# Running maxima of the recurrent gates spread by DMA in place of matmuls, in a two-block transformer kernel

## The edit

The matmul that spreads a row of `gA` is gone in both layers, with its PSUM bank's use (the bank counter still steps, so later products keep their banks) and the small VectorE copy that freed it. ScalarE issues eight DMAs per layer behind the last output gate, each reading one row of `gA` and writing it to 128 partitions of `turned`; `arg` reads its operand there. In layer 0 these rows fill the whole of `turned`, so VectorE makes the four token differences of the layer's input anew during the attention (`turn_again`, after the work of jobs 4 to 7), and TensorE waits for them ahead of `merge1`. In layer 1 the differences lie in another buffer and are kept. The wait for the preceding head's weights, formerly ahead of the bank-freeing copy, stands ahead of the second `arg`.

```diff
@@ -68,6 +68,7 @@
 TAPS_AT = [[2, 3, 4, 2, 3, 3, 4, 3], [0, 3, 2, 3, 3, 2, 3, 3]]
 KEY_TAPS_AT = [[0, 1, 1, 0], [0, 1, 1, 1]]
 DIFF_NORM_AT = [10, 12]
+TURNS_AT = [4, 5, 6, 7]
 RING = 4
 FIRST_WEIGHTS = 8
 SLOT = 2048
@@ -469,14 +470,14 @@
         plan.take_units(f"gateT{l}", 2)
         for h in range(HEADS):
             plan.take_units(f"qk{l}.{h}", QT)
-            plan.take_units(f"A{l}.{h}.0", 1)
+            plan.bank_at += 1
             if h >= 2:
                 plan.take_units(f"hT{l}.{h - 2}", 2)
             if h in (1, 2):
                 value_unit((HEADS - 1) * QT + 2 * h - 1)
             if h:
                 plan.take_units(f"pv{l}.{h - 1}.1", nq)
-            plan.take_units(f"A{l}.{h}.1", 1)
+            plan.bank_at += 1
             if h in (0, 1):
                 value_unit((HEADS - 1) * QT + 2 * h)
             else:
@@ -809,6 +810,11 @@
 
         proj_mix = region_b[:, 0:2 * NT]
 
+        def running_max(l, h, d):
+
+            w = NT if l < DEPTH - 1 else SEQ
+            return turned_t[:, (2 * h + d) * w:(2 * h + d + 1) * w]
+
         def o_turned(h):
             return triple(region_b, 3072, KD // 2, h)
 
@@ -878,6 +884,7 @@
         gains_ready, resa_ready = sem("gains_ready"), sem("resa_ready")
         gsums_made, gsums_used = sem("gsums_made"), sem("gsums_used")
         unit_ready, first_x = sem("unit_ready"), sem("first_x")
+        maxima_landed = [sem(f"maxima{h}_landed") for h in range(HEADS)]
         qk_pair, swap_landed = sem("qk_pair"), [sem(f"swap{i}_landed") for i in range(2)]
         pre_sq, pre_sum, mix_scaled, hnorm2_ready = sem("pre_sq"), sem("pre_sum"), sem("mix_scaled"), sem("hnorm2_ready")
         isums_made, isums_used, conv_gated, osig_ready, aq_copied = (sem(n) for n in (
@@ -1230,13 +1237,6 @@
                                                   start=x == 0, stop=x == len(parts) - 1)
                         mm.then_inc(bank_full[u.bank], 1)
 
-                def running_max(h, d):
-                    u = plan.units[f"A{l}.{h}.{d}"][0]
-                    begin(u)
-                    row = 32 * d + h
-                    nc.tensor.matmul(bank[u.bank][:, 0:NT - c0], ident[:, row:row + 1].to_broadcast([P, P]),
-                                     gA[:, c0:NT], start=True, stop=True).then_inc(bank_full[u.bank], 1)
-
                 def turn_head(h):
                     pe.wait_ge(hnorm_ready, T.next(hnorm_ready))
                     for f, u in enumerate(plan.units[f"hT{l}.{h}"]):
@@ -1254,14 +1254,12 @@
                             mm = nc.tensor.matmul(bank[u.bank][:, 0:NT - t0], kT[:, 2 * h + f, j * P:(j + 1) * P],
                                                   qs[:, 2 * h + f, t0 - q0:NT - q0], start=f == 0, stop=f == 1)
                         mm.then_inc(bank_full[u.bank], 1)
-                    running_max(h, 0)
                     if h >= 2:
                         turn_head(h - 2)
                     if h in (1, 2):
                         value_tile(l, HEADS - 1, 2 * h - 1)
                     if h:
                         weights_of(h - 1, 1)
-                    running_max(h, 1)
                     if h in (0, 1):
                         value_tile(l, HEADS - 1, 2 * h)
                     else:
@@ -1447,8 +1445,11 @@
 
             def merge1(l, c0, in_pair):
 
+                full = c0 == 0
                 h, w = (NT - c0) // 2, NT - c0
                 for j in range(KD // 2):
+                    if j == 0 and full:
+                        pe.wait_ge(turned1_ready, T.next(turned1_ready, 4))
                     in_pair(f"ga{l}", j, IN_PAIRS + j)
                     b = plan.blocks[f"ap{l}"][j // 2]
                     if j == 0:
@@ -2014,6 +2015,15 @@
             def pre_square(p):
                 a_(sq2[:, 2 * p:2 * p + 2, :], res[:, 2 * p:2 * p + 2, X0:NT], ACT.Square).then_inc(pre_sq, 1)
 
+            def spread_maxima(l, c0):
+
+                act.wait_ge(gate_am, l + 1)
+                for h in range(HEADS):
+                    for d in range(2):
+                        row = 32 * d + h
+                        nc.scalar.dma_start(running_max(l, h, d), gA[row:row + 1, c0:NT].unsqueeze(1).to_broadcast([1, P, NT - c0])
+                                            ).then_inc(maxima_landed[h], 16)
+
             def value_copy(l, n):
                 u = plan.units[f"v{l}"][n]
                 full_bank(u)
@@ -2252,6 +2262,7 @@
                     chunk_step(l, WITH_OUTPUT_GATES, j)
                 chunk_step(l, WITH_OUTPUT_GATES, 4)
                 out_gate(3)
+                spread_maxima(l, c0)
                 table(EXP_LN)
                 act.wait_ge(v_room, A.next(v_room))
                 for n in range((HEADS - 1) * QT):
@@ -2680,15 +2691,14 @@
                 def weights_of(h, d):
                     ps = pieces(d, full)
                     cols = piece_columns(ps)
-                    u = plan.units[f"A{l}.{h}.{d}"][0]
-                    full_bank(u)
+                    top = running_max(l, h, d)
                     row = 32 * d + h
                     mask = cst("maskf" if d == 0 else "maskb", NT)
 
                     def arg(x):
                         j, t0, m, mc = ps[x]
                         dst = warg[:, (args[0] + x) % 2, 0:m * P]
-                        ins = v.scalar_tensor_tensor(dst, bank[u.bank][:, t0 * P - c0:(t0 + m) * P - c0],
+                        ins = v.scalar_tensor_tensor(dst, top[:, t0 * P - c0:(t0 + m) * P - c0],
                                                      aT[:, j * P + row:j * P + row + 1], mask[:, mc:mc + m * P],
                                                      ALU.subtract, ALU.add)
                         ins.then_inc(warg_ready, 1)
@@ -2704,11 +2714,13 @@
 
                             ins.then_inc(pw_ready, 1)
                             V.sent(pw_ready)
-                            dve.wait_ge(pw_ready, V.at(pw_ready, V.made["pw_ready"]))
-                            v.tensor_copy(mark, one).then_inc(bank_free[u.bank], 1)
 
                     emptied(dve, plan.units[f"qk{l}.{h}"][-1])
+                    if d == 0:
+                        dve.wait_ge(maxima_landed[h], 16 * 2 * (l + 1))
                     arg(0)
+                    if l or h or d:
+                        dve.wait_ge(pw_ready, V.at(pw_ready, V.made["pw_ready"]))
                     arg(1)
                     for x in range(len(ps)):
                         weigh(x)
@@ -2848,7 +2860,21 @@
                         gate_last_head()
                     if n >= 1 and n % 2 == 0:
                         store(n // 2 - 1)
+                    if l < DEPTH - 1 and n in TURNS_AT:
+                        turn_again(TURNS_AT.index(n))
                 store(len(jobs) // 2 - 1)
+
+            def turn_again(i):
+
+                k, q = KD // 2, 2 * P
+                t1, t2, t4, t3 = in_turned(0, True)
+                b11, b12 = hn[:, 0:k, 0:q], hn[:, 0:k, q:NT]
+                b21, b22 = hn[:, k:KD, 0:q], hn[:, k:KD, q:NT]
+                if i:
+                    dve.wait_ge(turned1_ready, V.made["turned1_ready"])
+                dst, x, y = [(t1, b12, b11), (t2, b22, t1), (t3, b22, b12), (t4, b21, t2)][i]
+                v.tensor_tensor(dst, x, y, ALU.subtract).then_inc(turned1_ready, 1)
+                V.sent(turned1_ready)
 
             def conv_norm(l, c0):
```

## The computation

```python
def step(carry, inp):
    c_mat, n_vec, m = carry
    qc, kc, vc, li, lf = inp
    cum = jnp.cumsum(lf, axis=-1)
    d_mat = jnp.where(lower, cum[..., :, None] - cum[..., None, :] + li[..., None, :], -jnp.inf)
    inter = cum + m[..., None]
    m_t = jnp.maximum(inter, jnp.max(d_mat, axis=-1))
    w_intra = jnp.exp(d_mat - m_t[..., None])
    ...
    s = jnp.einsum("bhtd,bhsd->bhts", qc, kc) * w_intra
    num = w_inter[..., None] * jnp.einsum("bhtd,bhde->bhte", qc, c_mat) + jnp.einsum("bhts,bhse->bhte", s, vc)
    ...
# then, per layer: per-head norm, output gate, attention branch, gated merge of three branches, feed-forward
```

## The kernel as it stood

| | us |
|---|---|
| measured time (median of 3) | 3324.45 |
| span of the profiled execution | 3321.8 |
| TensorE busy (PE) | 3276.7 (99%) |
| VectorE busy (DVE) | 2172.1 (65%) |
| ScalarE busy (ACT) | 676.7 (20%) |
| chain that ended last, PE's share | 94% |
| DMA engines' share of the span taken by weights (queue q1) | 37.6% |
| DVE `arg` (L2691), 128x512, one | 0.751 |
| DVE `weigh` (L2699), 128x512, SBUF operands only, one | 0.692 |
| DVE copy that frees the maximum's bank (L2708), one | 0.15 |
| DVE sum of 128x1024 in SBUF (L2857), one | 1.22 |
| issue of one DMA on SyncE's queue | 0.33 |
| one 1024 KB weight transfer, issue to landing | 4.8 |

### Its profile

The page is one execution under the profiler, slowest core; times in us unless marked ns, Lnnn a source line. Parts: engine busy times, 40 slices in busy tenths (PEclk is TensorE's granted clock), DMA queues, the critical chain, the costliest instruction groups (busy, mean ns, idle before and its releaser), DMA issues.

```text
span 3321.8 us, 54977 instructions
## 1 busy us (share of the span) xinstructions
PE 3276.7 (99%) x22922; PEld 2946.6 (89%) x22922; DVE 2172.1 (65%) x4373; ACT 676.7 (20%) x1659; POOL 187.3 (6%) x140
## 2 busy tenths in 40 slices
PE   8999999999999999999999999999999999999999
PEld 6888755888888889878999999988999999988999
DVE  3588654466664167764789785766586886665685
ACT  2101442112221021242122111124211212032211
POOL 0000000005443400000000000000000000000000
PEclk9999999999999999999999999999999999999999
DMA  6243001223223443413554445633444444633443
GB/s 243 78 178 127 26 26 64 101 89 127 89 89 109 146 155 140 177 39 123 183 183 167 166 171 178 178 130 115 151 168 166 165 171 157 191 127 127 153 166 127
DMA packets 67543, 453.80 MB, mean 137 GB/s; under 512 B 7520, under 2 KB 12000, under 8 KB 15200
## 3 DMA queue, kind: packets, MB, share of 16 engines
q1 hardware_dynamic: 66528, 446.09, 37.6%
q10 hardware_dynamic: 768, 4.20, 0.7%
HBM read 445.02 MB, written 1.05 MB: 134 GB/s over the span
## 4 chain that ended last, share of the span: by engine, by line
PE 94%; DVE 3%; ACT 2%; DMA 1%; issue 0%; SPq 0%; DVEq 0%; ACTq 0%
PE bank L1399 68%; PE bank L1076 12%; PE bank L1199 3%; PE bank L1739 3%; PE bank L1229 1%; PE bank L1141 1%; PE bank L1254 1%; PE bank L1126 1%; PE bank L1796 1%; PE bank L1344 1%; DMA weight_ring<-w_ada 0%; PE bank L1576 0%; PE bank L1322 0%; PE bank L1836 0%; PE bank L1663 0%
## 5 line engine op out<-in xcount | busy, mean ns | idle before, releaser
L1399 PE MATMUL bank<-normed,weight_ring 128*128 128x128 f32 (+1 forms) x5664 | 787.8, 294 | 4.5 <-ACT normed L1977 2.1
L1399 PEld LDWEIGHTS bank<-normed,weight_ring 128*128 128x128 f32 x5664 | 730.5, 192 | 39.9 <-issue 10.2
L1399 PE MATMUL bank<-normed,mixer_small 128*128 128x128 f32 (+1 forms) x3232 | 410.6, 281 | 0.0
L1399 PEld LDWEIGHTS bank<-normed,mixer_small 128*128 128x128 f32 x3232 | 388.8, 192 | 4.9
L1399 PE MATMUL bank<-region_a,weight_ring 128*128 128x128 f32 (+1 forms) x2128 | 294.4, 293 | 0.6 <-DVE region_a L2930 0.6
L1399 PEld LDWEIGHTS bank<-region_a,weight_ring 128*128 128x128 f32 x2128 | 272.1, 192 | 11.7 <-issue 2.0
L1399 PE MATMUL bank<-turned,weight_ring 128*128 128x256 f32 (+1 forms) x1136 | 223.6, 341 | 0.0
L1399 PEld LDWEIGHTS bank<-turned,weight_ring 128*128 128x128 f32 x1136 | 185.9, 191 | 21.2 <-issue 2.3
L3011 DVE TENSOR_TENSOR mixer_small<-weight_ring 128x512 f32<-128x512 f32 (+1 forms) x160 | 107.5, 672 | 85.0 <-PE bank L1399 71.5
L1399 PE MATMUL bank<-region_a,mixer_small 128*128 128x128 f32 (+1 forms) x1232 | 161.8, 282 | 0.0
L1399 PE MATMUL bank<-turned,mixer_small 128*128 128x128 f32 (+1 forms) x896 | 153.3, 322 | 1.1 <-DVE turned L3031 1.1
(11 more groups left out here) (358 smaller groups left out, 4873.2 us busy)
## 6 DMA issues: line engine op xcount, KB each, us to landing
weight_ring<-w_ada SPq DMA_DIRECT2D x48, 1024.0 KB, 5.5
weight_ring<-w_up SPq DMA_DIRECT2D x44, 1024.0 KB, 4.8
weight_ring<-w_f1up SPq DMA_DIRECT2D x44, 1024.0 KB, 4.8
weight_ring<-w_f2up SPq DMA_DIRECT2D x44, 1024.0 KB, 4.8
weight_ring<-w_gt SPq DMA_DIRECT2D x32, 1024.0 KB, 4.8
weight_ring<-w_qk SPq DMA_DIRECT2D x24, 1024.0 KB, 4.8
weight_ring<-w_v SPq DMA_DIRECT2D x20, 1024.0 KB, 5.6
weight_ring<-w_pj SPq DMA_DIRECT2D x16, 1024.0 KB, 4.8
```

The costliest lines, as they stand in the source:

```text
L1399: mm = nc.tensor.matmul(bank[u.bank][:, pair.columns(p)], lhs(k), rhs(k), start=begins and p in pair.opens and k == 0, stop=ends and p in ...
```

## A guess before measuring

TensorE was taken to bound the kernel, busy 88.02 of 90 us in layer 0's recurrence. Removed products of 10.3 us less 2.8 us gave 7.5 us net, with added work costing nothing: 3317 us, range 3313 to 3322.

## On the chip

Run time went up by 1.4%.

| | before | after |
|---|---|---|
| measured time, median, us | 3325.22 (4 runs, 3324.23 to 3326.69) | 3371.57 (4 runs, 3367.41 to 3377.38) |
| span of the profiled execution, us | 3321.8 | 3364.5 |

The change makes the kernel slower by 46.35 us: ratio 1.014, 95% interval 1.0128 to 1.0152. The two profiled executions differ by 42.7 us; the one after the change is the fastest of its four. The four lie 10 us apart, and the slower two show a lower mean granted clock (0.989 and 0.990 beside 0.992). No profile shows what they spent the extra time on.

A forecast was written before the change was run, and what follows sets the result against it.

The forecast's parts named there:

- sixteen DMA issues on ScalarE: Behind the last output gates: ScalarE is idle there and rows have over 30 us before the first head, so they cost nothing.
- The rival: Recurrence heads: reading one partition 128 times lands rows or weights late, VectorE then TensorE wait 20 us, 3337 us; slower 0.06.
- The gain in TensorE's stream: Recurrences of both layers: 10.3 us of removed products less 2.8 us leaves 7.5 us net.
- spreading products: TensorE's stream: eight removed per layer, 0.86 us each in layer 0 and 0.43 in layer 1, 10.3 us in all.
- new waits: TensorE waiting for VectorE's weights: 1.2 and 0.6 us at the layers' first heads, 1 us at last heads over both.
- One reason that I gave for a smaller loss: VectorE in the recurrence: an operand in SBUF instead of PSUM saves some 0.06 us of each 0.75 us operation.
- The second making of the token differences: Layer 0's attention: four VectorE differences, 5 us in all, one per job and long before use, cost nothing.

## Looking back

### Why the prediction was wrong

The kernel took 3371.57 us; I had forecast 3317 us in a range of 3313 to 3322, and slower was given 0.06.

**The step that failed: sixteen DMA issues on ScalarE cost nothing because ScalarE is idle there.** I took the issue for a short instruction, as the weights' 0.33 us issues on SyncE are, and looked only at when the rows would land. The eight issues of layer 0 held ScalarE's stream for 47.83 us, the eight of layer 1 for some 28 us. ScalarE's next work was to empty the PSUM banks of the value products; TensorE filled the free ones and waited 30.6 us in layer 0 and 10.9 us in layer 1. This is the main cause of the loss. With the same transfers issued by SyncE instead, the kernel took 3323.32 us, 48.25 us less, although they were just as slow (32 us from issue to landing) and held SyncE for 56 us: SyncE had nothing urgent behind them. That ScalarE was busy for only 5 of 20 us there (300 to 320 us before the change) said that it had time to spare, not that it could be stopped for 48 us.

**Why the issues were held.** Each row goes from one partition to 128, so one partition is read 128 times, and a row followed the last one only every 9.6 us: 256 KB at 27 GB/s. When each transfer of the same size, number and packets read every partition once instead (so that nothing was spread), it landed in 2.6 us; ScalarE, still issuing, was held 5.75 us, and the kernel took 3322.25 us. The Trainium skill, "SBUF — State Buffer", section on the DMA port swizzle, says that a DMA's bandwidth depends on how many of 16 ports its partitions reach, with about 27 GB/s for one port. The measured 27 GB/s agrees; no run tells the port apart from the partition itself.

**Held by what is outstanding.** With four transfers per layer, as slow each, ScalarE was held for 14.1 us and the kernel took 3322.75 us. With SyncE issuing all eight, each of the last four issues took 9.6 us, and 4.8 us in layer 1 with half the bytes: the pace at which rows pass. That a few are taken on and each further one waits for room in the queue is the reading that fits; how many transfers or descriptors it takes was not isolated. The Trainium skill, "DMA: Bandwidth & Descriptors", section "Issuing engines are not separate DMA queues", says that issuing from several engines saves only the sequencer's time to initiate a DMA, usually small beside the DMA. Here it was not small: ScalarE spent 47.83 us on issues, of the 79.3 us from the first issue to the last landing.

**The rival had the slow transfer right and its way to the time wrong.** I named the one partition read 128 times as the strongest way to a slower kernel, through rows or weights that land late, at 3337 us. The transfers were that slow, but no row was late. With SyncE issuing, and so without the stall, the last landed at 379.4 us, for a head whose first subtraction came at 402.8 us, and weights were issued over 40 us late at no cost. The route was the instruction stream of the engine that issues.

**The clock added to the stall.** While TensorE waited, its granted clock fell to 0.50 (1.2 GHz). In layer 0, 34.7 us of delay are 30.6 of waiting, about 1.5 of slow products at the restart (the column sum took 1.87 us of the stream, 0.86 before; the next 32 matmuls 7.59, 7.07 before), and some 2.5 that the execution already had. In layer 1, 14.5 us are 10.9 of waiting and most of the rest slow restart: twelve matmuls took 5.22 us there, where at the full-clock pitch of 0.216 us they take 2.6, and the column sum 1.02 where it took 0.43.

**The gain in TensorE's stream was 5.0 us, not 7.5.** That spreading products took 0.86 us each in layer 0 and 0.43 in layer 1, 10.3 us in all, stands. I took off 2.8 us for new waits; 5.3 would have been right. From the transposes ahead of the first head to the attention, all four kernels without these products save 3.3 of the 6.9 us in layer 0 and 1.7 of the 3.4 in layer 1. In layer 0, TensorE's waits for VectorE and ScalarE rose from 2.0 to 4.7 us: at the first head from 0.20 to 1.8 us, where I had allowed 1.2 more, at the last from 1.16 to 1.6, and to 0.9 and 0.4 us at two places that I hadn't looked at. At layer 1's first head the wait rose from 0.42 to 1.36 us, where I had allowed 0.6.

One reason that I gave for a smaller loss was wrong: `arg` with its operand in SBUF was to take some 0.06 us less than from PSUM. It took the same, 752 ns for 128x512 after the change and 751 before (groups of instructions in layer 0's recurrence, before and then after; count, busy us, mean ns):

```profile
L2691 DVE SCALAR_TENSOR_TENSOR region_b<-bank,mixer_small,constants 128x512 f32<-128x512 f32 x8 | 6.0, 751 | 10.2 <-PE bank L1237 10.0
```

```profile
L2701 DVE SCALAR_TENSOR_TENSOR region_b<-turned,mixer_small,constants 128x512 f32<-128x512 f32 x8 | 6.0, 752 | 9.8 <-ACT region_b L2075 5.7 <-issue 2.9 <-DVE region_b L2752 1.0
```

The three kernels without the stall measured only 2.4 to 3.5 us below the kernel before, with intervals that touch or include no difference. The profile of the kernel with SyncE issuing shows where the rest of the 5.0 us went in that execution. It entered layer 0's value products 1.4 us late (the four changed kernels' profiles are 1.3 to 2.6 us late there, ahead of any difference in TensorE's stream; whether by chance is open). It lost 1.3 us in layer 1's attention: behind a wait of 1.9 us that the kernel before has too, its clock was 0.57 from 1476 to 1480 us, and eight matmuls took 3.4 us of the stream instead of 1.8. It lost another 1.7 us where the second block begins, and some 0.3 us elsewhere. So its span ends only 0.3 us below the one of the kernel before. The kernel before has a stretch at low clock at the start of the second block as well, and the kernel with four rows has none in the attention. Whether the change makes such stretches more frequent stays open.

**The second making of the token differences cost nothing**, as I had said: the distance to the kernel before is 31.4 us at the start of layer 0's attention (428.07 and 459.48 us) and still 31.4 at the first product of `merge1`, which uses them (543.50 and 574.92).

### What to carry to other kernels

Ask of every DMA that is issued from a compute engine's stream what stands behind it in that stream: if the queue is full, the engine stops, whatever its busy share. Before spreading one partition to all by DMA, count bytes over the rate of one partition (27 GB/s here, 9.6 us for 256 KB), and compare that with the 0.86 us of TensorE that it saves, and with when the row is needed; issue such transfers from an engine with nothing urgent behind, or few at a time. A product taken out of TensorE's stream is worth its length only where the inputs of the next product are early by more than that: here 5.0 of 10.3 us.

### What the runs showed of the hardware that was not expected

- A 256 KB transfer that reads one partition 128 times takes 9.6 us of the queue, and nearly all 16 DMA engines show as busy (share 0.87 to 0.95 from 322 to 350 us) while 26 to 29 GB/s move. One that reads 128 partitions once lands in 2.6 us.
- Weights on another queue are caught in it: 1024 KB, 4.7 us to landing as a rule, took up to 34.3 us beside the rows.
- A DMA issue can hold its engine: on ScalarE 0.6 us for the first, 7.4 for the second, 16.4 and 13.3 for the sixth and seventh of eight; on SyncE 9.6 us for each of the last four.
- After 30.6 us of idleness TensorE ran at 1.2 GHz for its first 3 us or so of work, and at 0.94 to 1.00 after that.
- The clock can fall in one execution and not in another behind the same short wait: behind TensorE's 1.9 us wait in layer 1's attention it was 1.00 in the kernel before and 0.57, over 4 us, in the one with SyncE issuing.
- A 128x512 float32 VectorE operation of this form takes as long with its first operand in SBUF (752 ns) as in PSUM (751 ns).
